# Reordering one decoder layer on eight cores: u groups between the heads' keys, one ring of six pages, eight weight slots, the gated half of the output projection first

## The chip, the cores and the metric

The kernel runs on the 8 cores of one Trainium2 chip, each core working on its own share with no traffic between them. The metric is device time in microseconds (us) of the slowest core. TensorE (PE) does matmuls, VectorE (DVE) and ScalarE (ACT) elementwise work, GpSimd (POOL) a few sums and the gathers of cache pages, SyncE (SP) issues nearly all other transfers. Each engine runs its own list of instructions in order, and they wait for each other by semaphores.

## The reference

One layer of a hybrid decoder: 512 prompt tokens and 8 sample tokens, each sample token with 4096 cached positions in 32 pages. Float32 throughout.

```python
z = rmsnorm(h, g_mix) @ w_in              # 2048 -> q|k|v|u|v_g, 8 groups of 128 columns each
# mixer A: differential attention, 8 heads, two softmax maps, ALiBi bias, causal
w = softmax(s1) - lam * softmax(s2);  o = rmsnorm(w @ v, g_sub) * (1 - lam_init)
# mixer B: gMLP gate in chunks of 128 positions
u = gelu(z_u); gv = rmsnorm(gelu(z_g), g_v); sg = u * (tril(w_s) @ gv + b_s)
h = h + concat([o, sg]) @ w_out           # 2048 -> 2048
h = h + square(relu(rmsnorm(h, g_ffn) @ w_up)) @ w_down     # 2048 -> 8192 -> 2048
h = h + (p @ w_ple_proj) * sigmoid(rmsnorm(h, g_ple) @ w_ple_gate)
y = rmsnorm(h)                            # also returned: new k, v and v_g rows
```

## The kernel before, in words

Each core owns 64 prompt tokens and one sample token (65 columns, TO), and needs keys and values of all 512 prompt tokens and of its sample token's 32 cache pages. Weights stream from HBM as slabs of 128 x 2048 float32 (1.05 MB). SP issues them in the order of their numbers into SBUF slots; `slab(s)` first waits until the slab that held the slot before has been used. The first part of the program has three slots (slab number modulo 3), the second part five.

The first part, by slabs and PSUM groups:
1. **q**: 8 units of 16 matmuls (one slab each, L598), then 4 units of u. Meanwhile the prompt's x arrives in four parts (`x_rest`), is squared, scaled and split into a high and a low part (`x_hi`, `x_lo`).
2. **keys**: per head, 96 matmuls (L614) over 514 columns, in two PSUM banks. Banks alternate, (0,1) and (2,3). The weight slab is first split, in two pieces, into `w_hi` (ACT, L909) and `w_lo` (DVE, L1192), in a ring of three pieces. Between heads PE makes the prompt's scores (L633) and turns the softmax weights of an earlier head (L644). DVE evicts the keys (L1225, L1226), adds bias and takes the maximum, joins the two maps, and scores three cache pages per head (L1265 and L1267).
3. **v_g**: 8 units (L598).
4. **sums**: PE sums the prompt's inputs weighted by attention, 16 tiles `ft` of 4 matmuls from 4 slabs `x_keys` (L653), evicted by DVE into `xv` (L1342). From tile 4 on, value pages are weighed between them (`weigh`, L673): each page is split by ACT (L986) and DVE (L1350) in the same ring of three, 1 or 2 pages per tile, and 2 after each v unit.
5. **v**: 8 units, then the attention result of the sample token is turned, merged and normalised, with the last 4 u units between.

K pages and V pages have a ring of three buffers each, filled by POOL's indirect DMAs (L515).

The second part, "wide", is one stream of 160 slabs: output projection (4 column groups of 4 slabs), up (16 groups of 4), down (4 groups of 16), gate (4 groups of 4). A slab is two pieces. Each is split by ACT (L1029) and DVE (L1461) in the ring of three and multiplied in 6 matmuls (3 products, 2 tiles; L834). Groups alternate between two banks. Work after a group (add to `res`, turn, scale, split) is put on the engines a fixed number of pieces after its end. The wide slots are the three old ones, one that is free after the keys (`weight_slot_keys`), and one that is free at the end of the first part (`weight_slot_sums`).

The order in which DVE, ACT, PE and SP do all this is written out by hand. A DVE instruction that waits holds up all DVE instructions behind it.

Of the kernel before, what the change touches and what calls it, by code (L numbers as in the profile page):

```python
# [18 lines left out]
F32 = mybir.dt.float32  # L19
F32R = mybir.dt.float32r  # L20
# [12 lines left out]
G = 8  # L33
# [33 lines left out]
U_EARLY = G // 2  # L67
Q0 = 0
UA0 = Q0 + H
K0 = UA0 + U_EARLY  # L70
GV0 = K0 + H
X0 = GV0 + G
V0 = X0 + OUTS
UB0 = V0 + H
OUT0 = UB0 + G - U_EARLY
# [6 lines left out]
SLOTS_FIRST, SLOTS = 3, 5  # L82
SLOT_KEYS, SLOT_SUMS = SLOTS_FIRST, SLOTS_FIRST + 1
SECOND_ORDER = (SLOT_KEYS,) + tuple(s % SLOTS_FIRST for s in range(OUT0 - SLOTS_FIRST, OUT0)) + (SLOT_SUMS,)


def slot_of(slab):
    return slab % SLOTS_FIRST if slab < OUT0 else SECOND_ORDER[(slab - OUT0) % SLOTS]
# [12 lines left out]


E_Q, E_UA = 0, H
E_K = E_UA + U_EARLY
E_GV = E_K + H
E_X = E_GV + G
E_V = E_X + KT
E_UB = E_V + H
GROUPS = E_UB + G - U_EARLY
ACC_BANKS = 4  # L110
RING = 3
K_HALF = 258

X_PARTS = 4

# [10 lines left out]

# [6 lines left out]
PIECES = PIECES_PER_SLAB * (SLABS - OUT0)  # L133
# [9 lines left out]
def wide_pieces(e):  # L143
    return PIECES_PER_SLAB * (DOWN_SLABS if WIDE[e][0] == DOWN else OUT_SLABS)


LAST_PIECE, _at = [], -1
for _e in range(len(WIDE)):
    _at += wide_pieces(_e)
    LAST_PIECE.append(_at)  # L150
# [3 lines left out]
def wide_bank(e):  # L154
    return e % 2 * 2

PAGES_SCORED_PER_UNIT = 3  # L160
WEIGH_X, WEIGH_V = (2, 1, 2, 1), 2


def weighed(ft):

    return sum(WEIGH_X[t % SLAB_K] for t in range(SLAB_K, ft + 1))

MIX_PARTS = ((0, H), (H, H + G // 2), (H + G // 2, KT))  # L170
# [8 lines left out]
def up_group(g):  # L179
    return E_UA + g if g < U_EARLY else E_UB + g - U_EARLY  # L180
# [34 lines left out]
def build_layer(nc, t_in, t_out):  # L215
    with ExitStack() as ctx:
# [15 lines left out]
        g_sq = x_mid.again().tensor("g_sq", [P, G, TC])  # L232
        mix = x_mid.tensor("mix", [P, KT, TO])
# [4 lines left out]
        xv = x_mid.again().tensor("xv", [P, KT * XV + H * OWN])  # L238
        x_mid.sub(KT * XV * 4)
# [1406 lines left out]
```

## Time and profile before

| | |
|---|---|
| three runs | 891.1, 897.59 and 928.36 us; median 897.59 |
| the profiled execution, slowest core (6): span | 888.3 us |
| spans of the eight cores in it | 878.3 to 888.3 us |
| PE busy, share of span | 807.2 us, 91% |
| DVE | 636.3 us, 72% |
| ACT | 473.5 us, 53% |
| POOL | 131.6 us, 15% |
| moved by DMA | 257.68 MB, mean 290 GB/s |

The span runs from the first to the last instruction of the core. All moments in this document are us from the span's start. Shares of busy time are means over stages with different limits, so the stages are read one by one: in each, which wait ends last. "PEclk" is the share of TensorE's full clock that was granted.

### The profile page before, as it was taken

The page shows a single profiled execution, that of the slowest core. Times are in us where ns is not written, and L with a number is a line of the kernel's source. Part 1 is how long each engine was busy: PE and PEld are TensorE (multiplying, and loading weights), DVE is VectorE, ACT ScalarE, POOL GpSimd, SP SyncE. Part 2 cuts the span into 40 slices and gives each one's busy share as a digit, 9 for nine tenths or more (in the row PEclk, how much of TensorE's full clock was granted, in tenths as well). Part 3 has the DMA queues.
Part 4 walks back from the last instruction along what each step waited for, and adds up shares of the span by engine and source line. Part 5 has one row for each costly group of instructions (what it writes and reads, how often), then busy time and mean ns, then how long its engine had stood idle before and what let it go on. Part 6 is the DMA issues. An engine that isn't in the chain of part 4 may idle for free.

```text
span 888.3 us, 10686 instructions; the slowest of 8 cores (878.3 to 888.3 us)
## 1 busy us (share of the span) xinstructions
PE 807.2 (91%) x4230; PEld 534.8 (60%) x4230; DVE 636.3 (72%) x697; ACT 473.5 (53%) x547; POOL 131.6 (15%) x115
## 2 busy tenths in 40 slices
PE   4698999998999979869999999999999999999884
PEld 4697999997444758635555555555545545454442
DVE  3823898975755433658888887888778878787785
ACT  3424122131234323447877777777767667676774
POOL 2840322222133420000001111011000000000000
PEclk9898999999999999889999999999999999999998
DMA  8977555679576897899999999999999999999980
GB/s 254 296 227 242 202 200 192 219 256 314 199 258 222 263 309 229 272 323 341 341 347 332 345 338 342 329 344 346 336 338 340 343 338 332 343 342 337 335 313 25
DMA packets 42789, 257.68 MB, mean 290 GB/s; under 512 B 4974, under 2 KB 7166, under 8 KB 16370
## 3 DMA queue, kind: packets, MB, share of 16 engines
q1 hardware_dynamic: 33108, 222.47, 74.2%
q0 software_dynamic: 9632, 34.53, 12.1%
q8 instruction: 33, 0.54, 0.3%
q14 instruction: 16, 0.13, 0.1%
HBM read 255.92 MB, written 1.07 MB: 289 GB/s over the span
## 4 chain that ended last, share of the span: by engine, by line
PE 51%; DMA 30%; DVE 8%; ACT 7%; issue 3%; POOL 0%; SPq 0%; ACTq 0%; DVEq 0%
PE acc L834 23%; DMA weight_slot<-wide 11%; PE acc L614 10%; PE acc L598 8%; DMA weight_slot<-w_in 7%; DVE w_lo L1461 6%; ACT w_hi L1029 5%; DMA v_page<-cache_v,rows 4%; PE acc L653 4%; DMA weight_slot_keys<-wide 4%; DMA weight_slot_sums<-wide 3%; DMA weight_slot<-x_keys 1%; DVE w_lo L1350 1%; PE ps_n L673 1%; PE ps_o L673 1%
## 5 line engine op out<-in xcount | busy, mean ns | idle before, releaser
L1461 DVE TENSOR_TENSOR w_lo<-weight_slot,w_hi 128x1024 fp32r<-128x1024 f32 x192 | 235.8, 1243 | 60.0 <-ACT w_hi L1029 57.2
L1029 ACT ACTIVATE w_hi<-weight_slot 128x1024 fp32r<-128x1024 f32 x192 | 201.5, 1058 | 86.8 <-DMA weight_slot<-wide 48.4
L834 PE MATMUL acc<-w_hi,in_hi 128*65 128x512 f32 x384 | 155.3, 404 | 14.6 <-DVE w_lo L1461 13.6
L834 PE MATMUL acc<-w_lo,in_hi 128*65 128x512 f32 x384 | 151.9, 395 | 0.0
L834 PE MATMUL acc<-w_hi,in_lo 128*65 128x512 f32 x384 | 151.6, 395 | 0.0
L834 PE MATMUL acc<-w_hi,hid_hi 128*65 128x512 f32 x256 | 103.9, 406 | 8.5 <-DVE w_lo L1461 7.8
L598 PE MATMUL acc<-x_chunk,weight_slot 128*128 128x129 f32 x640 | 82.7, 293 | 28.1 <-DMA weight_slot<-w_in 27.5
L834 PE MATMUL acc<-w_hi,hid_lo 128*65 128x512 f32 x256 | 100.6, 393 | 0.0
L834 PE MATMUL acc<-w_lo,hid_hi 128*65 128x512 f32 x256 | 100.6, 393 | 0.0
L598 PEld LDWEIGHTS acc<-x_chunk,weight_slot 128*128 128x128 f32 x640 | 80.7, 208 | 30.1 <-DMA weight_slot<-w_in 14.1
L834 PEld LDWEIGHTS acc<-w_hi,in_hi 128*65 128x65 f32 x384 | 52.2, 136 | 73.4 <-DVE w_lo L1461 38.2
L1461 DVE TENSOR_TENSOR w_lo<-weight_slot_keys,w_hi 128x1024 fp32r<-128x1024 f32 x64 | 78.7, 1243 | 22.7 <-ACT w_hi L1029 22.2
L1461 DVE TENSOR_TENSOR w_lo<-weight_slot_sums,w_hi 128x1024 fp32r<-128x1024 f32 x64 | 78.5, 1244 | 19.4 <-ACT w_hi L1029 18.6
L1029 ACT ACTIVATE w_hi<-weight_slot_keys 128x1024 fp32r<-128x1024 f32 x64 | 67.1, 1057 | 28.5 <-DMA weight_slot_keys<-wide 21.3
L1029 ACT ACTIVATE w_hi<-weight_slot_sums 128x1024 fp32r<-128x1024 f32 x64 | 67.1, 1057 | 26.7 <-DMA weight_slot_sums<-wide 15.5
L834 PEld LDWEIGHTS acc<-w_hi,in_lo 128*65 128x65 f32 x384 | 52.3, 136 | 37.4 <-issue 0.8
L986 ACT ACTIVATE w_hi<-v_page 128x1024 fp32r<-128x1024 f32 x32 | 33.6, 1056 | 68.5 <-DMA v_page<-cache_v,rows 68.5
L834 PEld LDWEIGHTS acc<-w_lo,in_hi 128*65 128x65 f32 x384 | 52.5, 137 | 25.8 <-issue 0.6
L834 PEld LDWEIGHTS acc<-w_hi,hid_hi 128*65 128x65 f32 x256 | 34.5, 135 | 49.4 <-DVE w_lo L1461 25.1
L567 POOL TENSOR_TENSOR relu_sq<-relu 65x512 f32<-65x512 f32 x16 | 23.8, 1485 | 272.5 <-ACT relu L1093 272.5
L1350 DVE TENSOR_TENSOR w_lo<-v_page,w_hi 128x1024 fp32r<-128x1024 f32 x32 | 38.7, 1221 | 33.6 <-ACT w_hi L986 33.4
L653 PE MATMUL acc<-wt,weight_slot 128*128 128x512 f32 x128 | 57.3, 594 | 1.4 <-DMA weight_slot<-x_keys 1.4
(226 smaller groups left out, 1059.7 us busy)
## 6 DMA issues: line engine op xcount, KB each, us to landing
weight_slot<-wide SPq DMA_DIRECT2D x96, 1024.0 KB
weight_slot<-w_in SPq DMA_DIRECT2D x40, 1024.0 KB
weight_slot_keys<-wide SPq DMA_DIRECT2D x32, 1024.0 KB, 11.8
weight_slot_sums<-wide SPq DMA_DIRECT2D x32, 1024.0 KB, 11.8
weight_slot<-x_keys SPq DMA_DIRECT2D x4, 1024.0 KB
x_raw<-x_rest SPq DMA_DIRECT2D x4, 770.0 KB, 16.5
wp<-w_proj SPq DMA_DIRECT2D x1, 2048.0 KB
x_chunk<-x_chunk SPq DMA_DIRECT2D x2, 516.0 KB, 4.6
```

The source lines that it names most:

```text
L567: pool.tensor_tensor(relu_sq[:, j % 2, :], relu[:, j % 2, :], relu[:, j % 2, :], ALU.mult).then_inc(relu_squared, 1)
L598: ins = pe.matmul(acc[:, bank, 0:cols], w[:, k, :], moving(k), start=(k == 0), stop=(k == KT - 1))
L614: ins = pe.matmul(acc[:, bank, 0:b - a], w[:, m % W_RING, at], x[:, k, a:b], start=(k == 0 and w is w_hi and x is x_hi), stop=(k == KT - 1 ...
L653: ins = pe.matmul(acc[:, bank, :], x[:, c, ft % SLAB_K * P:(ft % SLAB_K + 1) * P], wt[:, c, :, :].rearrange("p h n -> p (h n)"), start=(c ...
L673: ins = pe.matmul(bank[0:2 * H, :], probs_two[:, g, i, :, :].rearrange("p a c -> p (a c)"), v[:, (K_PIECES + g) % W_RING, i * BANK:(i + 1) ...
L834: ins = pe.matmul(acc[0:TO, bank, :], x[:, t, :], w[:, (V_PIECES + m) % W_RING, k * BANK:(k + 1) * BANK], start=(t == 0 and x is hi and w ...
L986: act.activation(w_hi[:, (K_PIECES + g) % W_RING, :], v_page[:, g % RING, :], ACT.Copy).then_inc(whi_done, 1)
L1029: act.activation(w_hi[:, m_all % W_RING, :], slot[slot_of(s)][:, at:at + PIECE], ACT.Copy).then_inc(whi_done, 1)
L1350: dve.tensor_tensor(w_lo[:, at, :], v_page[:, g % RING, :], w_hi[:, at, :].bitcast(F32), ALU.subtract).then_inc(wlo_done, 1)
L1461: dve.tensor_tensor(w_lo[:, m_all % W_RING, :], slot[slot_of(s)][:, at:at + PIECE], w_hi[:, m_all % W_RING, :].bitcast(F32), ALU.subtract) ...
```

## The change

- **Order of the first part.** The u units move: unit u of group h now follows the keys of head h, all eight of them. The x parts arrive one slab later, and the first q slab and x_chunk arrive in halves, gains first. `keys(0)` waits for `x_lo` part by part.
- **Banks.** Keys always use banks (0,1), u units banks 2 and 3 in turn.
- **Splitting of key weights.** Between the evictions of heads h-1 and h, DVE and ACT split pieces 2h+2 and 2h+3 (the slab of head h+1), as before; ACT's split of 2h+2 now comes behind the keeping of the keys and the exponents of head h-2, and DVE's behind the maximum of head h-2, and 2h+3 comes behind three page scorings, not one.
- **Pages.** K and V pages share one ring of six (`page`). Four pages are scored per head, not three. POOL's constants no longer wait for the q units.
- **Sums.** All 32 value pages are weighed in the 16 tiles, two per tile (three at tiles 5 and 10), from tile 1 on; none beside the v units.
- **End of the first part.** With no u units left there, the sample token's merge and norm move into the first ten pieces of the output projection, which starts with its gated half (tiles 8 to 15) for all four column groups, in four banks, and then the attention half.
- **Slots.** Three more wide slots in the pages' memory, eight in all; after 40 wide slabs two of them go to `w_proj` (`wp`). SP issues wide slabs 0 and 1 ahead of the v slabs, and 2 to 4 among them.

```diff
-SLOTS_FIRST, SLOTS = 3, 5
+SLOTS_FIRST, SLOTS = 3, 8
-RING = 3
+RING = 6
+    order = [(e, ks) for half in ((2, 3), (0, 1)) for e in range(OUTS) for ks in half]
 def weighed(ft):
-    return sum(WEIGH_X[t % SLAB_K] for t in range(SLAB_K, ft + 1))
+    return min(NPG, 2 * ft + ft // 5) if ft > 0 else 0
 def banks_of(group):
-    if E_K <= group < E_GV:
-        return (0, 1) if (group - E_K) % 2 == 0 else (2, 3)
-    return (group % ACC_BANKS,)
+    if group < E_KU or group >= E_GV:
+        return (group % ACC_BANKS,)
+    h, is_up = (group - E_KU) // 2, (group - E_KU) % 2
+    return (2 + h % 2,) if is_up else (0, 1)
...
 # SP, slab(s)
+                elif KU0 <= held < GV0 and (held - KU0) % 2 == 0:
+                    sp.wait_ge(wlo_done, 2 * ((held - KU0) // 2 + 1))
                 elif held >= 0:
                     sp.wait_ge(group_done, last_group(held) + 1)
...
+            for s in range(6, V0):
                 slab(s)
+            slab(OUT0)
+            slab(OUT0 + 1)
+            for s in range(V0, V0 + 4):
+                slab(s)
+            slab(OUT0 + 2)
+            slab(V0 + 4)
+            slab(OUT0 + 3)
+            slab(V0 + 5)
+            slab(OUT0 + 4)
+            slab(V0 + 6)
+            slab(V0 + 7)
...
 # PE
             for h in range(H):
                 keys(h)
...
                 if h >= 1:
                     scores(h - 1)
+                unit(KU0 + 2 * h + 1, up_group(h), chunk_cols, TC)
                 if h >= 2:
                     turn_weights(h - 2)
...
+            for ft in range(KT):
+                sum_inputs(ft)
+                for g in range(weighed(ft - 1), weighed(ft)):
+                    weigh(g)
...
 # ACT, keys
             for h in range(H):
-                if h < H - 1:
-                    split_key_hi(2 * h + 2)
-                if h >= 2:
-                    exponents(h - 2)
-                if h < H - 1:
+                if 1 <= h and 2 * h + 3 < K_PIECES:
                     split_key_hi(2 * h + 3)
                 keep(h)
+                if h >= 1:
+                    exponents(h - 1)
+                if 2 * h + 4 < K_PIECES:
+                    split_key_hi(2 * h + 4)
...
 # DVE, keys
             for h in range(H):
+                score_pages(1)
+                if 1 <= h and 2 * h + 3 < K_PIECES:
+                    split_key_lo(2 * h + 3)
+                if h >= 1:
+                    score_pages(1)
+                keys(h)
+                if h >= 1:
+                    bias_and_max(h - 1)
+                if 2 * h + 4 < K_PIECES:
+                    split_key_lo(2 * h + 4)
+                up_gates(h)
+                if h >= 1:
+                    join(h - 1)
+                score_pages(1)
                 if h >= 2:
-                    bias_and_max(h - 2)
+                    weights_out(h - 2)
                 score_pages(1)
...
 # DVE, sums
+            for ft in range(KT):
+                sums_out(ft)
+                if ft >= 2:
+                    split_values_lo(weighed(ft - 2) + W_RING, weighed(ft - 1) + W_RING)
...
 # wide, ACT and DVE: pieces after which the sample token's norm is put
+SQUARES_AT, NORMS_AT, ROOTS_AT, SCALED_AT, PARTS_AT = 3, 4, 5, 6, 8
             for m in range(PIECES + LAG):
                 if W_RING <= m < PIECES:
                     split_lo(m)
+                if m == SCALED_AT:
+                    norm_scale()
+                if m == PARTS_AT:
+                    mix_lo(2)
```

On SP, the slabs of heads 0 to 4 stood before as slabs 12 to 16, one row each; each waits for the unit or head three slabs earlier:

```order
L443 DMA weight_slot0_49<-w_in 128x2048 [waits group_done]
L443 DMA weight_slot1_50<-w_in 128x2048 [waits group_done]
L443 DMA weight_slot2_51<-w_in 128x2048 [waits group_done]
L443 DMA weight_slot0_49<-w_in 128x2048 [waits group_done]
L443 DMA weight_slot1_50<-w_in 128x2048 [waits group_done]
```

and now slabs 11 to 16, those of u 1, head 2, u 2, head 3, u 3 and head 4:

```order
L502 DMA weight_slot2_51<-w_in 128x2048 [waits w_lo_done]
L502 DMA weight_slot0_49<-w_in 128x2048 [waits group_done]
L502 DMA weight_slot1_50<-w_in 128x2048 [waits w_lo_done]
L502 DMA weight_slot2_51<-w_in 128x2048 [waits group_done]
L502 DMA weight_slot0_49<-w_in 128x2048 [waits w_lo_done]
L502 DMA weight_slot1_50<-w_in 128x2048 [waits group_done]
```

A head's slab took the slot of the head three earlier; now the slab of head h+2 takes the slot that u unit h uses last, and a u slab that of a head's slab as soon as it is split.

On DVE, from the eviction of head 2's keys on (`k_t`; `w_lo<-weight_slot1` is the split of the first piece of head 4, `page` or `k_page` a cache page being scored), the program had before:

```order
L1225 TENSOR_TENSOR k_t_89<-acc,rstd_102 128x258 [waits s_done,own_kept,group_done]
L1226 TENSOR_TENSOR k_t_89<-acc,rstd_102 128x256
L1192 TENSOR_TENSOR w_lo_91<-weight_slot1_50,w_hi_90 128x1024 [waits w_hi_done]
L1234 ISA sc_81,row_m_116<-ps_s,dist_112 128x512 [waits p_ready,s_done]
L1234 ISA row_m_116 128x1
L1237 TENSOR_SCALAR row_n_117<-row_m_116 128x1 [waits s_left]
L1265 TENSOR_TENSOR k_page_70<-k_page_70,q_all_80 128x1024 [waits k_page_in0]
```

and has now:

```order
L1336 TENSOR_TENSOR k_t_89<-acc,rstd_103 128x258 [waits s_done,own_kept,group_done]
L1337 TENSOR_TENSOR k_t_89<-acc,rstd_103 128x256
L1345 ISA sc_80,row_m_117<-ps_s,dist_113 128x512 [waits p_ready,s_done]
L1345 ISA row_m_117 128x1
L1348 TENSOR_SCALAR row_n_118<-row_m_117 128x1 [waits s_left]
L1296 TENSOR_TENSOR w_lo_91<-weight_slot1_50,w_hi_90 128x1024 [waits w_hi_done]
L1258 TENSOR_TENSOR u_act_104<-acc,rstd_103 128x65 [waits group_done]
L1356 RECIPROCAL row_r_120<-row_l_119 128x1 [waits p_ready]
L1360 TENSOR_SCALAR mix_w_121<-lam_sel_112,row_r_120 128x128 [waits row_r_ready]
L1376 TENSOR_TENSOR page_69<-page_69,q_all_79 128x1024 [waits page_in3]
```

The split of the same piece stands in nearly the same place, behind the eviction and the maximum and in front of u's eviction, the join and the page scorings; what is new is when its slab can have arrived.

On DVE in the sums stage (`xv` is the eviction of a tile, `w_lo<-v_page` or `w_lo<-page` the split of a value page), tiles 5 to 8 before:

```order
L1342 TENSOR_SCALAR xv_60<-acc,gains_98 128x512 [waits group_done]
L1350 TENSOR_TENSOR w_lo_91<-v_page_71,w_hi_90 128x1024 [waits w_hi_done] x2
L1342 TENSOR_SCALAR xv_60<-acc,gains_98 128x512 [waits group_done]
L1350 TENSOR_TENSOR w_lo_91<-v_page_71,w_hi_90 128x1024 [waits w_hi_done]
L1342 TENSOR_SCALAR xv_60<-acc,gains_98 128x512 [waits group_done]
L1350 TENSOR_TENSOR w_lo_91<-v_page_71,w_hi_90 128x1024 [waits w_hi_done] x2
```

and tiles 3 to 6 now:

```order
L1451 TENSOR_SCALAR xv_58<-acc,gains_99 128x512 [waits group_done]
L1459 TENSOR_TENSOR w_lo_91<-page_69,w_hi_90 128x1024 [waits w_hi_done] x2
L1451 TENSOR_SCALAR xv_58<-acc,gains_99 128x512 [waits group_done]
L1459 TENSOR_TENSOR w_lo_91<-page_69,w_hi_90 128x1024 [waits w_hi_done] x2
L1451 TENSOR_SCALAR xv_58<-acc,gains_99 128x512 [waits group_done]
L1459 TENSOR_TENSOR w_lo_91<-page_69,w_hi_90 128x1024 [waits w_hi_done] x2
L1451 TENSOR_SCALAR xv_58<-acc,gains_99 128x512 [waits group_done]
L1459 TENSOR_TENSOR w_lo_91<-page_69,w_hi_90 128x1024 [waits w_hi_done] x3
```

Every tile now carries two or three splits, where before one and two alternated.

## Rows read from the trace of the kernel before

**Rows 1.** Stretches: us, busy (instructions) of PE, PEld, DVE, ACT, POOL, PEclk, DMA share, GB/s
```profile
0.00:81.00 81.00, 55.77 (x400) 53.55 (x400) 36.40 (x43) 28.43 (x40) 35.05 (x37) 0.92 0.88 264
81.00:185.00 104.00, 104.00 (x835) 100.63 (x835) 91.39 (x125) 23.29 (x39) 30.65 (x24) 1.00 0.58 195
185.00:221.20 36.20, 31.91 (x275) 30.78 (x273) 21.81 (x32) 9.64 (x17) 7.54 (x8) 1.00 0.93 314
221.20:346.70 125.50, 119.50 (x547) 69.52 (x547) 63.36 (x90) 41.87 (x47) 34.58 (x30) 0.99 0.74 248
346.70:389.80 43.10, 34.61 (x209) 27.69 (x208) 22.43 (x40) 16.61 (x23) 0.00 (x0) 0.92 0.86 277
389.80:828.00 438.20, 417.03 (x1788) 229.10 (x1788) 356.30 (x320) 315.40 (x337) 23.75 (x16) 0.99 1.00 340
```
**Rows 2.** Chain of waits, 170 to 240: start us, us, what
```profile
171.66 11.53 PE acc L614 x96
183.19 0.86 PE ps_s L633 x2
184.04 0.89 PE ps_t L644 x8
184.93 3.58 PE acc L598 x32
...
197.44 9.36 DMA weight_slot<-w_in
...
210.78 10.26 DMA weight_slot<-x_keys
...
221.18 13.99 PE acc L653 x32
```
**Rows 3.** Chain of waits, 370 to 400
```profile
375.15 14.62 DMA weight_slot_keys<-wide
...
389.79 1.06 ACT w_hi L1029
```
**Rows 4.** Timeline of DVE at the start of the keys: start us, us, engine, instruction
```profile
84.96 2.56 DVE L1214 RECIPROCAL rstd<-rstd 128x385 f32<-128x385 f32 x1
```
**Rows 5.** Timeline of PE: start us, us, instructions, idle before and its releaser
```profile
303.09 3.73 PE L598 MATMUL acc<-xv,weight_slot 128*128 128x130 f32 x32
...
306.57 0.47 PE L673 MATMUL ps_n<-w_hi,probs_two 128*16 128x512 f32 x1
...
308.50 3.73 PE L598 MATMUL acc<-xv,weight_slot 128*128 128x130 f32 x32
...
319.07 0.40 PE L673 MATMUL ps_n<-w_hi,probs_two 128*16 128x512 f32 x1 [1.41 <-DVE w_lo L1350]
...
364.29 6.65 PE L598 MATMUL acc<-xv,weight_slot 128*128 128x129 f32 x32 [3.89 <-DMA weight_slot<-w_in]
```
**Rows 6.** Groups by line, 81 to 221: shapes, count, busy us, mean ns, idle before and releaser
```profile
L1267 DVE TENSOR_REDUCE s_raw<-k_page 128x16 f32<-128x1024 f32 x31 | 37.8, 1220 | 1.1
L1265 DVE TENSOR_TENSOR k_page<-k_page,q_all 128x1024 f32<-128x1024 f32 x31 | 37.8, 1218 | 6.4 <-DMA k_page<-cache_k,rows 6.4
L1192 DVE TENSOR_TENSOR w_lo<-weight_slot,w_hi 128x1024 fp32r<-128x1024 f32 x14 | 17.3, 1238 | 7.7 <-ACT w_hi L909 7.6
L1255 DVE TENSOR_TENSOR wt<-ps_t,rstd_key 128x256 f32<-128x256 f32 x8 | 3.3, 419 | 1.2 <-issue 0.6 <-PE ps_t L644 0.6
L1225 DVE TENSOR_TENSOR k_t<-acc,rstd 128x258 f32<-128x258 f32 x8 | 3.3, 418 | 0.2 <-PE acc L614 0.2
```
**Rows 7.** Groups by line, the whole span
```profile
L1350 DVE TENSOR_TENSOR w_lo<-v_page,w_hi 128x1024 fp32r<-128x1024 f32 x32 | 38.7, 1221 | 33.6 <-ACT w_hi L986 33.4
L1342 DVE TENSOR_SCALAR xv<-acc,gains 128x512 f32<-128x512 f32 x16 | 11.9, 748 | 18.6 <-PE acc L653 18.6
L1470 DVE RECIPROCAL o_rs<-o_rs 128x520 f32<-128x520 f32 x1 | 3.4, 3403 | 1.5 <-ACT o_rs L1046 1.5
```

More of the change, by code:

```diff
@@ L79, with wide_slots @@
 SLABS = OUT0 + 2 * OUTS * OUT_SLABS + UP_OUTS * OUT_SLABS + OUTS * DOWN_SLABS
-SLOTS_FIRST, SLOTS = 3, 5
-SLOT_KEYS, SLOT_SUMS = SLOTS_FIRST, SLOTS_FIRST + 1
-SECOND_ORDER = (SLOT_KEYS,) + tuple(s % SLOTS_FIRST for s in range(OUT0 - SLOTS_FIRST, OUT0)) + (SLOT_SUMS,)
+SLOTS_FIRST, SLOTS = 3, 8
+SLOT_KEYS, SLOT_SUMS, SLOT_PAGES = 3, 4, 5
+PAGE_SLOTS_UNTIL = 40
+def wide_slots():
+    order = [SLOT_KEYS, SLOT_SUMS, SLOT_PAGES, SLOT_PAGES + 1, SLOT_PAGES + 2]
+    order += [s % SLOTS_FIRST for s in range(OUT0 - SLOTS_FIRST, OUT0)]
+    held = list(order)
+    while len(held) < SLABS - OUT0:
+        slot = held[-len(order)]
+        if len(held) >= PAGE_SLOTS_UNTIL and slot in (SLOT_PAGES, SLOT_PAGES + 1):
+            order.remove(slot)
+            slot = held[-len(order)]
+        held.append(slot)
+    return held
+SLOT_OF = [s % SLOTS_FIRST for s in range(OUT0)] + wide_slots()
 def slot_of(slab):
-    return slab % SLOTS_FIRST if slab < OUT0 else SECOND_ORDER[(slab - OUT0) % SLOTS]
+    return SLOT_OF[slab]
 def landed(slab):
@@ L286, in build_layer @@
         x_chunk = o_early.tensor("x_chunk", [P, KT, TC])
+        g_final = o_late.again().tensor("g_final", [TO, D])
         o_all = o_late.tensor("o_all", [P, H, TO])
@@ L452, in _ @@
-            for s in range(1 + X_PARTS, OUT0 - 1):
-                slab(s)
-                if s == V0:
-                    slab(OUT0)
-            sp.wait_ge(k_used, NPG)
-            sp.wait_ge(v_used, NPG)
-            sp.dma_start(wp[:, :, :], t_in["w_proj"]).then_inc(late_in, 16)
-            slab(OUT0 - 1)
-            for s in range(OUT0 + 1, SLABS):
-                slab(s)
-                if slot_of(s) == SLOT_SUMS and s < OUT0 + SLOTS:
+            sp.dma_start(x_chunk[:, half(0), :], t_in["x_chunk"][:, half(0), :]).then_inc(chunk_in[0], 16)
@@ new lines, in _ @@
+            sp.dma_start(slot[0][:, 0:HALF_K * P], slab_source(0)[:, 0:HALF_K * P]).then_inc(first_half_in, 16)
+            sp.dma_start(x_chunk[:, half(1), :], t_in["x_chunk"][:, half(1), :]).then_inc(chunk_in[1], 16)
+            sp.dma_start(slot[0][:, HALF_K * P:], slab_source(0)[:, HALF_K * P:]).then_inc(slab_in[0], 16)
+            slab(1)
+            slab(2)
+            rest(0)
+            slab(3)
+            rest(1)
+            slab(4)
+            rest(2)
+            slab(5)
+            rest(3)
@@ L753, in _ @@
                     ins.then_inc(tail_done, 1)
-                if i == 3:
+                if f == 1 and i == 3:
                     pe.wait_ge(ws_ready, 2)
@@ L975, in _ @@
                            ).then_inc(probs_hi_done, 1)
+            act.wait_ge(gv_gelu, G)
+            act.activation(g_sq[:, :, :], g_act[:, :, :], ACT.Square).then_inc(gv_squared, 1)
             def split_values_hi(first, last):
-                for g in range(first, last):
-                    act.wait_ge(v_in[g % RING], 16 * (g // RING + 1))
+                for g in range(first, min(last, NPG)):
+                    n = NPG + g
+                    act.wait_ge(page_in[n % RING], 16 * (n // RING + 1))
```

656 lines of the change are left out of this document (336 added, 320 removed).

## The prediction

> **What bounds the kernel now.** I read the windows by stage first. From 389.8 to 828 the 16 DMA engines are busy all the time at 340 GB/s [rows 1]. A slab of 1.0486 MB then costs 3.09 us, so 142 slabs fill these 438 us, while PE still has some slack. Extra slots can't speed this stretch: its rate is the DMA's. The 60 us behind it are consumers working off the last slabs, and the change leaves their code alone. So a single moment decides: when the stream of wide slabs becomes saturated. I measure it by the landing of the sixth wide slab, at 389.8, which the chain shows as the 14.62 us transfer with ACT's split behind it [rows 3]. The span ends 888.3 - 389.8 = 498.5 us later, and I keep that.
>
> Ahead of it the limits differ. From 81 to 185 PE is busy 104.0 of 104.0 us and DMA only 0.58 [rows 1]: a head is 11.53 (keys) + 0.86 (scores) + 0.89 (turn) = 13.28 us of PE [rows 2], and DVE is busy 91.4 of the 104. From 185 to 221.2 the DMA limits (0.93, 314 GB/s). From 221.2 to 346.7 PE does the sums, the value pages and part of v, 119.5 of 125.5 us busy. From there to 389.8 PE waits for transfers [rows 1]. The change takes PE work out of the DMA-bound places and puts it in the PE-bound one, and fetches keys and pages earlier. That can only pay if DVE and PE, tightly ordered against each other, don't wait for one another.
>
> **The start.** Eight q slabs, the x parts, x_chunk and the first key slab are 13.7 MB. At 264 GB/s [rows 1] they take 52 us, at 300 (an estimate between 264 and 340) 46; I take 48. With a first split, `keys(0)` starts at 50.4, where before it started at 81.0. It ends, with the sum of squares' spreading of 0.86 us, at 62.8. Now a new gap: keys always use the same two banks, so `keys(1)` needs the eviction of head 0, and this needs the roots. Behind the sum of squares (64.4) come ACT's roots and a table load, DVE's small chain, its reciprocal of 2.56 us [rows 4], one page scoring of 1.22 + 1.22 and two eviction pieces of 0.42 [rows 6]: about 73.9. u 0 keeps PE busy until 68.0, so PE stands for 5.9 us. After such an idle the clock is halved for a while: the unit behind a wait of 3.89 us took 6.65 us [rows 5] where one takes 3.58 [rows 2], so up to 3.0; I take 2.4 for this one. `keys(1)` ends at 73.9 + 11.53 + 2.4 = 87.8.
>
> **The period of the heads.** PE's own work is now 11.53 + 0.86 + 3.57 (a u unit) + 0.89 = 16.85 us [rows 2]. DVE has in one period two splits (2.48), four pages (9.76), eviction (0.83), bias and maximum (0.9), join (0.44), weights (0.42) and u's gate (0.23): 15.1. So neither alone passes 16.85. But the order ties them. The slab of head h+2 now goes to the slot of u h, which PE leaves 0.86 + 3.57 = 4.43 us after the end of `keys(h)`. It lands λ later; ACT splits its first piece (1.06 [rows 3]), DVE too (1.24). This split stands ahead of 12.9 us of DVE work: u's gate, join, pages, weights, the second split and the eviction of head h+1. `keys(h+2)` waits for that eviction, as the banks are the same, and takes 11.53. Two periods are therefore at least 4.43 + λ + 1.06 + 1.24 + 12.9 + 11.53 = 31.2 + λ. For λ the trace has no request onto a half-loaded queue. The lower bound is 3.1, the slab at the full 340 GB/s [rows 1]; the upper is 9.4 to 10.3, the two transfers of the DMA-bound stretch [rows 2]. That gives a period of 17.2, or 20.3 to 20.8. The queue will carry 2 slabs and 4 pages (4.2 MB) in a period, about 225 GB/s, well under 314 and above the 195 of before. So λ lies between the ends, and I take 6: P = 18.6.
>
> By the Trainium skill's page "DMA: Bandwidth & Descriptors", section on the anatomy of one DMA (the gpsimd path), a transfer costs about 2.0 us and its bytes over 436 GB/s, so a slab would be here 4.4 us after its request. That is the price of a transfer alone and for another path than SP's; P would be 17.8 and the heads end 5 us sooner. This trace's 9.36 us [rows 2], under a loaded queue, doesn't agree with it.
>
> From the end of `keys(1)`, six periods lead to 87.8 + 6 × 18.6 = 199.4. PE's slack shows as gaps of 3 to 5 us ahead of every second head (2 × (18.6 - 16.85) = 3.5, more where λ is longer). Three or so will halve the clock, 1.2 each (the lighter half of the 3.0 above): +3.6, 203. Scores, the last u and what it waits for: +5.4, so v_g starts at 208.4. Its eight units, a score and two turns are 8 × 3.57 + 0.86 + 2 × 0.89 = 31.2, and 1.4 for a late slab: the first sum starts at 241.0, against 221.2 before [rows 2].
>
> **The sums.** Sixteen tiles at 3.45 and 32 pages at 0.93 (13.99 for four tiles [rows 2]; two pages in 308.50 - 306.57 = 1.93 [rows 5]), with 3.6 for the turns between them: 88.6. Before, the pages were spread over the v units as well. A tile with two pages is 5.4 us of PE, and DVE needs two splits and one eviction in it, 2 × 1.22 + 0.75 = 3.2 [rows 7], so by busy time there is room. The order again: in a ring of three pieces the second page of a tile is split behind the tile's eviction, which ends 0.75 us after the tile, and then takes 1.22, while PE is through with the first page 0.93 us after the tile. 0.75 + 1.22 - 0.93 = 1.0 us late, in every tile with two pages; the wait of 1.41 us for `w_lo` at 319.07 is of this kind [rows 5]. I count 1.0 in each of the nine plain tiles, 1.2 at tiles 5 and 10, 2.2 at the tiles behind them, and 2 at the start: 17.8. If the splits run ahead after all it is nothing; twice this can't be, since PE's waiting lets DVE catch up. End of the sums: 241.0 + 88.6 + 17.8 = 347.4.
>
> **From the sums to the sixth wide slab.** Now SP has nine slabs from V3 to the sixth wide one still to bring, 9.44 MB. At 277 GB/s [rows 1] it is 34.1 us; since the first is under way I take 33.0. Two things come on top. The merge and norm of the sample token now stand in the first ten wide pieces: its chain on DVE is the reciprocal of 3.40 us [rows 7] with three small ones of 0.43, 0.42 and 0.76 (estimates after the evictions of such size [rows 6, 7]), 5.0 us in which no `w_lo` is made, then about 2 of merging and 3 of ACT between them. For these 10 us the consumers stand; with eight slots filled the DMA stops too, for about half: +5.3. And what isn't fetched by then must be: `w_proj` (2.10 MB), x_tok, g_final and the k and v rows out (0.53 each), 3.69 MB at 340 GB/s, +10.9. The sixth slab, in this reckoning of bytes, lands at 347.4 + 33.0 + 5.3 + 10.9 = 396.6, against 389.8. **Sum: +6.8 us**, a span of 895.1. The profiled execution (888.3) is near the lowest of the three runs (891.1), so I add the shift to the median: 897.6 + 6.8 = 904.4, and forecast 904.
>
> **Rivals.**
> A, neither new wait shows: slabs land in 3 us and splits run ahead. Period 16.85 saves 6 × 1.75 + 3.6 = 14.1, the sums save 17.8: 872. For it speaks the room in both busy times, against it the orders above. 0.17.
> B, one of the two only: 904 - 14 or - 18, about 888. For it speaks that the two are of different stages. 0.18.
> C, slower by more than 2%: the slab of head h+2 lands 9 to 10 us after its request, the period is 20.5 (6 × 1.9 = 11.4 more) and each gap halves the clock at the full 3.0 (3 to 4 us more in the heads, 3 at the sums' start): +18, 922. It decides from a period of 20 on. For it speaks the one duration that the trace has for such a slab, 9.36 [rows 2]; against it the load, 225 GB/s. 0.22.
> D, the earlier start pays in full and the wide stretch starts early with eight full slots: the slots give at most 5 × 3.09 = 15 us, once, and only if consumers could catch up. PE needs about 2.8 of a slab's 3.09 us, 0.3 gained on each: 880. 0.03.
> The forecast: 0.40; its own range is 893 to 914.
>
> The Trainium skill, "TensorE: Matmul & The Clock Gate", section "HAM oscillation", describes a kernel whose waits for transfers leave PE cold at every step. By it the gaps ahead of each second head would each cost the full penalty, which is rival C's clock part; the unit of 6.65 us behind a wait [rows 5] agrees with the rule.
>
> **How the numbers follow.** The range takes in A and C, 872 to 922, and leaves the 2 in 10 beyond. About 2% is what a measurement of this kernel can tell from no change: 879.6 and 915.5. Faster: A and half of D, 0.20 with a little of B. Slower: C, 0.22. The rest, 0.58, within.
>
> **What would show it.** Right: `keys(0)` near 50; PE idle of some 6 us ahead of `keys(1)` by `k_t`; blocks of 96 key matmuls 18 to 19 us apart, every second one waiting for `k_t`, and DVE waiting there for `w_hi`, ACT for a key slab; a wait of 1 us for `w_lo` at the second page of a tile; the sums ending near 347; DMA below 1.00 for one short stretch in the first wide pieces. Wrong: a period of 16.85 (A or B) or above 20 (C); sums of 89 us (A or B); 498.5 us no longer between the sixth slab's equivalent and the end, if the wide stretch moves at another rate than 340 GB/s.

## The result and the profile after

The changed kernel took 956.21 us (median of 4 runs, 932.55 to 970.98), the kernel before beside it 895.37. The ratio is 1.048, with a 95% interval of 1.037 to 1.059: slower by more than 2%. Measured once more it was 1.040 (1.027 to 1.053). In some executions the cores of a die show a lower clock and take longer; the medians hold those too, the ratios don't.

The profiled execution of after has a span of 941.3 us on core 6, where the prediction had 895.1. The stretches of core 6, cut at the events (first key matmul, last key matmul, first sum, end of the sums, first wide matmul), answer to [rows 1]; the columns are the same:

```profile
0.00:60.60 60.60, 35.59 (x258) 34.27 (x258) 33.58 (x32) 23.70 (x30) 30.97 (x32) 0.94 0.83 241
60.60:217.80 157.20, 139.28 (x1059) 134.05 (x1060) 105.63 (x143) 25.28 (x42) 46.02 (x38) 0.93 0.69 225
217.80:259.20 41.40, 38.42 (x317) 37.30 (x317) 15.95 (x33) 8.91 (x21) 3.94 (x4) 0.96 0.77 252
259.20:371.00 111.80, 95.14 (x292) 40.21 (x292) 55.42 (x70) 42.93 (x49) 33.46 (x26) 0.97 0.56 189
371.00:415.10 44.10, 36.09 (x272) 35.22 (x270) 6.27 (x30) 4.74 (x7) 0.00 (x0) 0.86 0.74 249
415.10:450.00 34.90, 29.00 (x103) 16.26 (x104) 26.50 (x31) 18.99 (x21) 0.00 (x0) 0.78 0.81 277
450.00:600.00 150.00, 146.14 (x612) 84.44 (x611) 123.47 (x116) 109.25 (x124) 13.55 (x9) 0.87 0.96 312
600.00:880.00 280.00, 268.99 (x1136) 145.44 (x1135) 224.41 (x197) 195.86 (x204) 10.52 (x7) 1.00 1.00 339
```

In the heads PE is busy 139 of 157 us, and no engine takes the rest: it is waits. In the sums PE is busy 95 of 111.8, and the DMA engines, which should have been carrying weights ahead, stand at 0.56. Only from 600 on does the stream run at 339 GB/s.

What PE waited for, by the waits of after (us in total, times, longest):

```profile
PE acc L687 <- DMA weight_slot<-w_in: 32.0, 10, 13.2
PE acc L921 <- DVE w_lo L1549: 26.6, 41, 4.2
PE acc L707 <- DVE k_t L1337: 17.8, 5, 5.4
PE ps_n L774 <- DVE w_lo L1459: 16.5, 14, 2.0
```

and what it waited for in the kernel before:

```profile
PE acc L598 <- DMA weight_slot<-w_in: 31.4, 10, 13.0
PE acc L834 <- DVE w_lo L1461: 21.4, 47, 1.3
PE ps_n L673 <- DVE w_lo L1350: 5.9, 4, 3.1
```

The third wait of after, for `k_t`, is new, and the fourth is nearly three times as large as its like before (5.9 us): the keys wait for the eviction of the head before, the value pages for their low parts. Each is a chain. For the heads, from u unit 1 (behind the keys of head 1) to the keys of head 3, and on in the same way to those of head 5 (chain of waits: start us, us, what):

```profile
99.38 3.59 PE acc L687 x32
102.98 7.71 DMA weight_slot<-w_in
110.72 1.07 ACT w_hi L998
...
113.57 1.15 DVE page L1376
114.74 1.22 DVE s_raw L1378
...
120.73 1.13 DVE w_lo L1296
121.86 1.15 DVE page L1376
...
124.97 14.14 PE acc L707 x96
139.12 0.86 PE ps_s L734 x2
139.97 3.59 PE acc L687 x32
143.58 6.32 DMA weight_slot<-w_in
...
164.56 13.23 PE acc L707 x96
```

The u unit ends at 102.98 and frees the slot, the slab of head 3 lands 7.7 us later, ACT splits it, and only then do DVE's page scorings begin. Head 3 starts at 124.97, head 5 at 164.56: 39.6 us for two heads, 19.8 each. The 96 key matmuls take 13.2 to 14.1 us where they took 11.53 [rows 2], since the clock is at the lower of its two levels (1.2 of 2.4 GHz) for a while behind each gap: behind the gap ahead of head 3 the granted clock is 0.50 from 124 to 128, 0.71 from 128 to 132 and 1.00 from 132 on.

For the sums, in the same chain, one tile with its two pages:

```profile
268.20 3.45 PE acc L754 x8
271.68 0.75 DVE xv L1451
272.43 1.14 DVE w_lo L1459
273.61 0.64 PE ps_n L774 x2
274.25 0.46 PE ps_o L774 x2
274.71 3.45 PE acc L754 x8
```

The eviction and the split behind it stand between two pages; PE is idle for 1.05 of these 1.9 us (it weighs the first page meanwhile). A tile takes 6.5 us.

### The profile page after: what moved, and what is told of

Read it like the earlier page. It is cut to its first block, busy times and chain, and to the rows that moved or that the text cites. A ratio compares the mean times of both kernels' runs of the same rounds, so it can differ in the third digit from the quotient of the medians.

```text
span 941.3 us, 10682 instructions; the slowest of 8 cores (915.1 to 941.3 us)
## 1 busy us (share of the span) xinstructions
PE 834.1 (89%) x4230; PEld 551.2 (59%) x4230; DVE 636.7 (68%) x697; ACT 468.6 (50%) x543; POOL 138.5 (15%) x115
## 3 DMA queue, kind: packets, MB, share of 16 engines
q0 software_dynamic: 9632, 34.53, 11.5%
## 4 chain that ended last, share of the span: by engine, by line
PE 50%; DMA 28%; DVE 13%; ACT 5%; issue 3%; SPq 0%; DVEq 0%; ACTq 0%
PE acc L921 24%; DMA weight_slot<-wide 9%; PE acc L687 8%; DMA weight_slot<-w_in 8%; PE acc L707 7%; PE acc L754 6%; DMA weight_slot_keys<-wide 5%; DVE w_lo L1549 5%; DMA weight_slot_pages<-wide 5%; ACT w_hi L1128 3%; DVE w_lo L1459 2%; DVE page L1376 2%; DMA x_chunk<-x_chunk 1%; PE ps_n L774 1%; DVE s_raw L1378 1%
## 5 line engine op out<-in xcount | busy, mean ns | idle before, releaser
L1549 DVE TENSOR_TENSOR w_lo<-weight_slot,w_hi 128x1024 fp32r<-128x1024 f32 x148 | 180.8, 1241 | 44.2 <-ACT w_hi L1128 43.0
L1128 ACT ACTIVATE w_hi<-weight_slot 128x1024 fp32r<-128x1024 f32 x148 | 155.1, 1058 | 66.6 <-DMA weight_slot<-wide 35.7
L687 PEld LDWEIGHTS acc<-x_chunk,weight_slot 128*128 128x128 f32 x768 | 94.5, 203 | 32.0 <-issue 29.0
L1549 DVE TENSOR_TENSOR w_lo<-weight_slot_pages,w_hi 128x1024 fp32r<-128x1024 f32 x72 | 88.7, 1243 | 27.0 <-ACT w_hi L1128 26.6
L1128 ACT ACTIVATE w_hi<-weight_slot_pages 128x1024 fp32r<-128x1024 f32 x72 | 75.2, 1057 | 33.2 <-PE acc L921 18.0
L1549 DVE TENSOR_TENSOR w_lo<-weight_slot_keys,w_hi 128x1024 fp32r<-128x1024 f32 x50 | 62.0, 1251 | 17.0 <-ACT w_hi L1128 16.7
L707 PE MATMUL acc<-x_hi,w_hi 128*128 128x258 f32 (+1 forms) x256 | 56.0, 302 | 19.0 <-DVE k_t L1337 17.8
L1549 DVE TENSOR_TENSOR w_lo<-weight_slot_sums,w_hi 128x1024 fp32r<-128x1024 f32 x50 | 61.8, 1248 | 10.0 <-ACT w_hi L1128 9.4
L1081 ACT ACTIVATE w_hi<-page 128x1024 fp32r<-128x1024 f32 x32 | 33.6, 1056 | 60.9 <-PE ps_o L774 59.4
L1128 ACT ACTIVATE w_hi<-weight_slot_keys 128x1024 fp32r<-128x1024 f32 x50 | 52.5, 1057 | 22.8 <-DMA weight_slot_keys<-wide 13.3
L921 PEld LDWEIGHTS acc<-w_hi,hid_hi 128*65 128x65 f32 x256 | 34.5, 135 | 48.3 <-DVE w_lo L1549 22.8
```

Source lines behind the costliest of these rows:

```text
L687: ins = pe.matmul(acc[:, bank, 0:cols], w[:, k, :], moving(k), start=(k == 0), stop=(k == KT - 1))
L707: ins = pe.matmul(acc[:, bank, 0:b - a], w[:, m % W_RING, at], x[:, k, a:b], start=(k == 0 and w is w_hi and x is x_hi), stop=(k == KT - 1 ...
L921: ins = pe.matmul(acc[0:TO, bank, :], x[:, t, :], w[:, (V_PIECES + m) % W_RING, k * BANK:(k + 1) * BANK], start=(m == FIRST_PIECE[e] and k ...
L1081: act.activation(w_hi[:, (K_PIECES + g) % W_RING, :], page[:, n % RING, :], ACT.Copy).then_inc(whi_done, 1)
L1128: act.activation(w_hi[:, m_all % W_RING, :], slot[slot_of(s)][:, at:at + PIECE], ACT.Copy).then_inc(whi_done, 1)
L1549: dve.tensor_tensor(w_lo[:, m_all % W_RING, :], slot[slot_of(s)][:, at:at + PIECE], w_hi[:, m_all % W_RING, :].bitcast(F32), ALU.subtract) ...
```

## The yardstick of the experiments

Cores differ: some wait longer for their first slabs, and in several profiled executions pairs of cores show a granted clock of 0.81 for 100 us and more. So moments are means over those of the eight cores whose mean clock over the span is above 0.96 (N of them), read from PE's timeline; the last column is from the first wide matmul to the end of the span.

| kernel | N | first keys | keys end | sums start | sums end | first wide | span | behind it |
|---|---|---|---|---|---|---|---|---|
| before | 8 | 78.4 | 180.9 | 219.5 | | 367.4 | 882.8 | 515.4 |
| changed, run again | 8 | 58.6 | 215.6 | 254.6 | 363.6 | 405.2 | 919.4 | 514.2 |
| e1: sums' order | 4 | 59.0 | 216.9 | 255.6 | 344.0 | 383.2 | 897.0 | 513.8 |
| e2: keys' order | 6 | 55.8 | 194.3 | 232.2 | 341.7 | 383.3 | 897.0 | 513.7 |
| e3: both | 4 | 58.9 | 197.2 | 235.8 | 323.8 | 365.4 | 880.4 | 514.9 |
| e4: and v first | 4 | 57.0 | 196.3 | 234.4 | 322.9 | 357.4 | 874.4 | 516.9 |
| e5: and roots early | 8 | 57.2 | 187.2 | 225.8 | 313.7 | 348.3 | 863.8 | 515.5 |
| e6: e4, five slots | 8 | 58.3 | 196.9 | 236.2 | 325.3 | 359.9 | 882.1 | 522.2 |
| e8: e5, five slots | 8 | 57.9 | 188.8 | 227.5 | 315.5 | 350.1 | 870.5 | 520.4 |
| e7: e5, norm late | 8 | 58.0 | 188.1 | 225.7 | 313.7 | 348.4 | 864.1 | 515.7 |

(In the kernel before, sums and v overlap with the pages, so that the sums' end isn't comparable. Here "sums end" is the last matmul of the last tile; its pages and, in e0, their wait follow.) The last column hardly moves with the order of the first part. So the moment of the first wide matmul decides; what a run gains there it gains at the end, to within 3 us as long as there are eight slots (513.7 to 516.9).

Each row is one execution, and they come from different chips (e1 to e4 from one, the changed kernel again, e5 and e6 from a second, e8, e7 and e5 once more from a third). Two things speak for comparing them all the same. Over all executions, the cores whose clock is above 0.96 take 878.5, 879.0 and 878.5 us on average with the kernel before on these three chips. And the same average is 917.3 us for the changed kernel, 896.0 for e1, 900.3 for e2, 879.7 for e3, 873.8 for e4, 864.6 and 865.0 for the two measurements of e5, 879.2 for e6, 870.6 for e8 and 863.6 for e7, so only e2 and the kernel before are over 3 us away from their rows (3.3 and 4.3). The median of 900.20 us for the kernel before, beside e1 to e4, is no such yardstick, as every execution in it has a pair of cores with a mean clock below 0.96.

## The changed kernel again

> The changed kernel once more, unchanged, beside the other runs of this batch, since the one measurement of it comes from another job than the experiments. If the experiments' gains are real it stays 4 to 6% above the kernel before, and its heads start every 20 us, its sums take 109 to 111 us.

It took 927.54 us (median, 924.70 to 954.77), the kernel before 899.55. The heads and the sums are as in the first profile, and the first wide matmul comes 37.8 us later than before, the end 36.6. The first measurement's 941.3 us on core 6 has 7 us more behind the first wide matmul (526.2, against 519.6 on core 0), because core 6 had the clock of 0.81 from 450 to 550 and PE was then busy all the time (first core 0, then core 6; columns as in [rows 1]):

```profile
450.00:550.00 100.00, 97.03 (x436) 54.69 (x435) 88.24 (x86) 78.84 (x92) 8.87 (x6) 1.00 1.00 339
```
```profile
450.00:550.00 100.00, 100.00 (x407) 58.36 (x406) 82.91 (x81) 73.55 (x85) 7.53 (x5) 0.81 0.96 315
```

This part of the loss is not the change's; about 37 us are.

## e1: the order in the sums

```diff
             for ft in range(KT):
-                sums_out(ft)
                 if ft >= 2:
                     split_values_lo(weighed(ft - 2) + W_RING, weighed(ft - 1) + W_RING)
+                sums_out(ft)
```

> The changed kernel with one edit: in the sums stage VectorE splits the value pages of a tile ahead of that tile's eviction, not behind it. Theory (the order of eviction and split makes TensorE wait 1.1 to 1.2 us for the second page of each tile): the waits for w_lo in the sums go, the stage shrinks from 111.8 us on core 6 to about 92, and the kernel ends about 18 us earlier than the changed kernel (some 938 where that has 956). Rival (the bytes still to come set the end): the sums get shorter by as much, but PE then waits as much longer for the slabs of v, and the end moves by less than 5 us.

907.36 us (median, 904.84 to 909.50), the kernel before 900.20 beside it. The sums of the changed kernel shrink from 109.0 to 88.4 us, and the first wide matmul comes 22.0 us earlier than in the changed kernel run again, the end 22.4. The rival falls: nothing is given back at v. On a core at full clock PE now has no gap at all in the sums (core 5, the whole stage, then two tiles of its chain):

```profile
246.90:335.80 88.90, 88.87 (x293) 39.95 (x292) 56.20 (x69) 41.75 (x49) 32.76 (x26) 1.00 0.68 233
```
```profile
278.80 3.43 PE acc L754 x8
282.23 0.45 PE ps_n L774 x2
282.69 0.47 PE ps_o L774 x2
283.16 0.46 PE ps_n L774 x2
283.62 0.46 PE ps_o L774 x2
284.08 3.43 PE acc L754 x8
```

A tile takes 5.28 us where it took 6.5. The stall was worth 21 us, and it came from the order of two lines, not from a lack of DVE time.

## e2: the order in the heads

```diff
                 score_pages(1)
-                if 1 <= h and 2 * h + 3 < K_PIECES:
-                    split_key_lo(2 * h + 3)
                 if h >= 1:
                     score_pages(1)
+                if 1 <= h and 2 * h + 3 < K_PIECES:
+                    split_key_lo(2 * h + 2)
+                    split_key_lo(2 * h + 3)
                 keys(h)
                 if h >= 1:
                     bias_and_max(h - 1)
-                if 2 * h + 4 < K_PIECES:
-                    split_key_lo(2 * h + 4)
                 up_gates(h)
```

> The changed kernel with one edit: VectorE splits the first piece of head h+2's key weights not in front of u's gate, the join and three page scorings, but behind them, next to the second piece, just ahead of the eviction of head h+1. Theory (the late slab holds up everything behind the split on VectorE): with the slab landing 13.4 us after keys(h) ends there is now time, the period of the heads falls from 20.2 to about 16.9, the half-clocked stretches at the start of heads 3, 5 and 7 go, and the keys end 18 to 22 us earlier after the same start. Rival (keys always take the same two banks, so the next head waits for the eviction whatever the order): the period stays at 19 or more, and the time changes by less than 5 us.

924.90 us (median, 921.78 to 975.57). That is hardly less than the changed kernel, because cores 0 and 1 set the time, with a clock of 0.81 in the heads; on the six other cores the keys take 138.5 us from first to last where the changed kernel takes 157.0, and the first wide matmul comes 21.9 us earlier, of which 2.8 are an earlier start. Core 6 shows the heads without a gap:

```profile
96.12 11.51 PE acc L707 x96
107.63 0.86 PE ps_s L734 x2
108.49 3.57 PE acc L687 x32
112.06 0.89 PE ps_t L745 x8
112.95 11.53 PE acc L707 x96
```
```profile
PE acc L707 <- DVE k_t L1337: 5.4, 1, 5.4
```

The period is 16.83, PE's own work. The same two banks are used as before, so the rival falls: what held the eviction up was the late slab's split standing ahead of 13 us of other DVE work. The one wait for `k_t` that is left, 5.4 us, is that ahead of the keys of head 1. On core 0, at 0.83 on average, the same code has PE busy for 95.0 of 95.0 us and needs 19.2 per head:

```profile
105.00:200.00 95.00, 95.00 (x696) 92.10 (x695) 71.16 (x96) 15.40 (x25) 30.53 (x20) 0.83 0.74 222
```

## e3 and e4: both, and the slabs of v first

> Both edits together (splits ahead of the eviction in the sums; the first key piece split late). If the two stalls add up, the first wide matmul comes 36 to 40 us earlier than in the changed kernel and the kernel ends 35 us earlier, near 920, still above the kernel before because the start of the wide stream stands still for the slabs of v and the norm. If the stream of slabs is the limit behind the sums, it gains no more than the better one of the two alone, 18 to 20 us.

897.11 us (median, 896.35 to 904.72), the kernel before 900.20. The first wide matmul comes 39.8 us earlier than in the changed kernel, so the two stalls add up nearly in full. (Alone the edits gave 22.0 and 21.9, but e2 also started 2.8 us earlier. Counted from the first keys on, they gave 22.4 and 19.1, and both together 40.1.) With both gone the changed kernel is level with the one before: first wide matmul at 365.4 against 367.4. "Near 920" in the expectation had taken the first measurement as its base.

e4 then asks for the slabs of v together:

```diff
-            for s in range(V0, V0 + 4):
+            for s in range(V0, V0 + 8):
                 slab(s)
             slab(OUT0 + 2)
-            slab(V0 + 4)
             slab(OUT0 + 3)
-            slab(V0 + 5)
             slab(OUT0 + 4)
-            slab(V0 + 6)
-            slab(V0 + 7)
```

> Both edits, and SyncE asks for all slabs of v ahead of wide slabs 2 to 4, not mixed with them. Theory (the last slabs of v come late because wide slabs stand between them: 15.5 us for one of them): v ends 6 to 10 us earlier, and the end comes 4 to 8 us earlier than with both edits alone. Rival (the same bytes must come before the stream can run, in whatever order): the end moves by less than 2 us, since PE waits for wide slabs 2 to 4 where it waited for those of v.

898.57 us (median, 890.99 to 917.30; cores at 0.81 again set the time). On the four cores at full clock the first wide matmul follows the last sum after 34.5 us, not 41.6. These 7.1 us are what the order of the slabs is worth; with sums that end 0.9 earlier it comes 8.0 us earlier, and behind it 2.0 are given back. In e3 PE waited for a slab of v (core 5), in e4 it runs through (core 5):

```profile
345.28 15.00 DMA weight_slot<-w_in
360.28 0.14 issue
360.41 9.07 PE acc L687 x64
```
```profile
327.70 7.14 PE acc L683 x64
334.85 1.87 PE ps_n L861 x16
336.72 21.67 PE acc L683 x192
```

So the order in which the same bytes come matters while the consumers still wait for particular ones of them. Of the gain of 8, 6 arrive at the end of the span.

## e5: the roots early

```diff
 # PE: the prompt's sum of squares ahead of keys(0), not behind it
-                keys(h)
                 if h == 0:
...
                     ins.then_inc(ss_done, 1)
+                keys(h)
 # ACT: the two roots ahead of split_key_hi(2); DVE: both reciprocals ahead of split_key_lo(2),
 # lambda's chain behind the eviction of head 0
```

> Both edits and the slabs of v first, and in addition the prompt's sum of squares ahead of the keys of head 0 on TensorE, ScalarE's roots ahead of the third key piece, VectorE's reciprocals ahead of it too, and lambda's small chain behind the eviction of head 0. Theory (the wait of 5.4 us ahead of the keys of head 1 and its half-clocked start of some 2.5 us come from the roots and the reciprocal standing behind the keys of head 0): keys of head 1 start about 18 us after those of head 0, not 24, without a half-clocked stretch, everything behind is 6 to 8 us earlier, the end too. Rival (the start is bound by the slabs of the first keys and u): the second head waits for its slab as long, and the end moves by less than 2 us.

874.45 us (median, 871.68 to 936.00), the kernel before 899.55: ratio 0.980 (0.962 to 0.998). Run once more: 875.62 against 898.34, ratio 0.981 (0.969 to 0.993). Keys of head 1 now start 17 to 19 us after those of head 0 (core 6: 59.1 and 76.4), not 24 to 25.5, the keys end 9.1 us earlier than in e4, and so do the first wide matmul and, by 10.6, the end. That is more than expected. From head 0 to head 1 the heads gain 7.3 us on average, the gap, and from head 1 to head 2 another 2.1 (18.3 to 16.2), the half clock behind it. This version is faster than both kernels; that it is so by 2% or more than the one before isn't shown, as both intervals reach beyond 0.98.

> The version with all four edits (splits ahead of the evictions in the sums; first key piece split late; slabs of v first; roots early) once more, as the yardstick of the two variants beside it. Expected: 1.5 to 3% faster than the kernel before, its first wide matmul 17 to 20 us earlier than there.

## e6 and e8: five slots

The pages' memory takes no wide slab (`order = [SLOT_KEYS, SLOT_SUMS]` in `wide_slots`, and `w_proj` is asked for at the same place of the stream).

> Both edits and the slabs of v first, but with five wide slots, not eight (the pages' memory takes no wide slab; w_proj is loaded at the same place of the stream as before). Theory (the stream runs at 340 GB/s whatever the slots, and a slot only pays where the transfers would stand still): up to three slabs less are ready when the wide matmuls start, 3 times 3.09 us, of which the waiting of the first pieces hides a part: 3 to 9 us later at the end. Rival A (the three slots bring nothing, since all is bound by bytes before and after): within 2 us. Rival B (eight slots carry the stream over the gaps behind each group too): more than 12 us later.

887.96 us (median, 884.90 to 954.97), beside the kernel before at 899.55.

> All four edits, but five wide slots. If the three more slots are worth what the stretch between the first wide matmul and the end showed before (522.2 us with five, 516.9 with eight), it ends 4 to 7 us later than with eight. If that difference was only from another chip, within 2 us.

880.34 us (median, 876.57 to 896.82), beside 875.62 of e5 on the same chip. Behind the first wide matmul five slots need 520.4 and 522.2 us, eight 515.5 to 516.9 with the slabs of v first. The windows show where: from 350 to 400, on core 1 of e8 and on core 1 of e7 (eight slots),

```profile
350.00:400.00 50.00, 41.47 (x175) 24.08 (x174) 39.72 (x46) 30.78 (x34) 0.00 (x0) 0.93 0.88 290
```
```profile
350.00:400.00 50.00, 41.10 (x171) 23.13 (x172) 41.36 (x47) 31.30 (x35) 0.00 (x0) 0.93 1.01 331
```

PE does the same work in both; the stream stands still for an eighth of the time with five slots. (331 - 290) GB/s over 50 us is 2.05 MB, 6.0 us at 340 GB/s. From 400 to 450 both run at 343. e7 also has the norm later, but e5 run again, which differs from e8 in the slots alone, shows the same: the mean over the eight cores is 292 GB/s in e8, 332 in e5 run again and 333 in e7. So three more slots are worth 5 us, once, at the start of the stream, and nothing later.

## e7: the norm later, and b1: the kernel before with the sums' order

```diff
-SQUARES_AT, NORMS_AT, ROOTS_AT, SCALED_AT, PARTS_AT = 3, 4, 5, 6, 8
+SQUARES_AT, NORMS_AT, ROOTS_AT, SCALED_AT, PARTS_AT = 8, 9, 10, 11, 13
```

> All four edits, and the sample token's norm (squares, sums, roots, VectorE's reciprocal of 3.4 us, the scaling) placed behind wide pieces 8 to 13, not 3 to 8. Theory (VectorE's 5 us without a split stop TensorE and, with all slots full, the transfers, wherever they stand): within 2 us. Rival (it is the nearness to the start, when everything is full, that makes it cost): 3 to 6 us earlier at the end.

871.95 us (median, 871.25 to 873.27), ratio 0.979 (0.971 to 0.988) to the kernel before. Behind the first wide matmul 515.7 us, e5 had 515.5 and, run again, 515.8 (six cores): the place of the norm is worth nothing that these runs can tell. Its cost isn't shown to be nothing: a version without those 5 us on DVE was not tried.

> The kernel before with the one edit of the sums (VectorE splits the value pages ahead of the tile's eviction). There only every second tile has two pages, and TensorE waits 5.9 us in all for w_lo. If that order is a cost of its own wherever it stands, the sums and v shrink by 3 to 6 us, and since slabs are late behind it (3.9 us at v, 14.6 us for the sixth wide slab), the end comes only 0 to 4 us earlier. Rival: splits now wait for pages and delay the evictions, and it gets slower.

892.30 us (median, 882.72 to 898.53) beside 898.34, where the kernel before has 884.62 to 908.77: no difference that can be told. On the six cores at full clock the first wide matmul moves by 0.9 us. Where a tile has two pages only every second time, PE's wait is small, and the slabs are late behind it anyway.

## Why the prediction was wrong

Forecast: 904 us, within 2%; measured 956, slower by 4.8% and, again, by 4.0%. The mechanisms of both stalls were named and shown right; the sum (+6.8 us, where the change cost about 37) came out some 30 us too low, and the chance of "slower" (0.22) with it. Two steps failed: the start, which left out the work queued on PE, and the stretch behind the sums, which counted bytes and not the order in which PE needs them. On core 6 of the profiled execution the forecast is missed by 941.3 - 895.1 = 46.2 us: 10.3 at the start, 4.6 in the heads, 3.4 at v_g, 5.4 in the sums and 22.6 behind them. Step by step, on that core:

- **The start: wrong.** `keys(0)` was to start at 50.4, 48 us of transfers and a split. PE's last wait for a transfer did end at 50.3. But it was for the slab of the seventh q unit, and then PE had still two q units to do, 9.0 us with part of them at the lower clock (two at full clock are 7.1). DVE's split of the first key piece stood behind the eviction of the last one, 1.15 us more, and `keys(0)` started at 60.65. The step took the landing of the slab for the start, and left out the units queued ahead on PE. 10.3 us, carried through to the end.
- **The gap ahead of `keys(1)`: right.** 5.9 and 2.4 of half clock forecast, 5.4 and 2.3 measured; the cause as forecast, by e5.
- **The period of the heads: the mechanism right, the size 1.2 to 1.5 us short.** P = (31.2 + λ)/2 with λ = 6 gave 18.6. λ was 7.7, 6.3 and 7.6 us in the chain, and each pair of heads paid 1.7 to 2.6 us for its half clock, where I had 1.2: (31.2 + 7.2 + 2)/2 = 20.2, and 19.8 to 20.2 were measured. From the first keys to the last: 157.2 against 152.6. e2 shows the tie by taking it away.
- **The landing time of a slab.** It took 6.3 to 7.7 us in this stage, with the queue at 225 GB/s, below the 9.36 us of the DMA-bound stretch [rows 2]. By the Trainium skill ("DMA: Bandwidth & Descriptors", the anatomy of one DMA, the gpsimd path) it would have been 4.4 us, an estimate from its fit; this trace is above that.
- **v_g: nearly right.** 38.0 us from the keys' end to the first sum forecast, 41.4 measured on core 6; over the cores it is 39.0 against 38.6 before.
- **The sums: the mechanism right, the size nearly.** 17.8 us of stalls and 106.4 in all forecast; e1 takes away 20.6, and core 6 took 111.8. The waits for `w_lo` were 16.5 us, so this term was nearly right. PE's own work was short: 88.6 forecast and 95.1 measured, where core 5 of e1 has 88.9. About 3 us of this, an estimate, are the stretch from 335 to 345, whose granted clock was 0.68; and a tile was 6.5 us, where my working has 3.45 + 1.86 + 1.0 = 6.3. (The rows named for 3.45 give 13.99 / 4 = 3.50; 3.45 is what was measured.) There were 14 such waits, so DVE didn't catch up as the working had thought possible.
- **Behind the sums: wrong.** "Since the first is under way I take 33.0" counted nine slabs as one stream. PE needs those of v first, and they stood behind wide slabs 2 to 4: one of them took 15.5 us to land, and the first wide matmul came 44 us after the sums. e4 shows that 7.1 us of this were the order of SP. And the transfers stood still for 0.26 of the stretch to 415.1 and 0.19 of that to 450, 11.5 and 6.6 us, where I had 5.3 in all. (From 371 to 450 SP waited 40.4 us for PE and 29.3 for `w_lo` to free slots.) Together, and with the clock of 0.81 on core 6, which cost about 7, 22.6 us between the end of the sums and the end of the span.
- **"Extra slots can't speed this stretch": half right.** With eight slots the stretch behind the first wide matmul keeps its length (514 to 517 us) whatever precedes it. But rival D's slots are worth 5 us at its start, as the pair e5 and e8 shows; they just can't pay for 37. (Rival D has PE at about 2.8 us for a slab; 417.03 us of 438.2 [rows 1] are 2.94 of each 3.09.)

The sixth slab was a poor yardstick. Its landing can come early while the consumers stand and the stream then stops; I patched this with bytes "still owed". The first wide matmul needs no patch: in every kernel of the table the end follows 514 to 522 us later.

Rival C was the nearest, slower by more than 2%, but for its reason (slabs 9 to 10 us late) only in part: λ stayed below 8. The measured price of the half clock, 1.7 to 2.6 us a gap, lies between its 3.0 and my 1.2, and the two steps that failed (the start and the stretch of v) weren't in any of the rivals. Behind each gap 96 key matmuls took 13.2 to 14.1 us, and 11.5 where e2 leaves none. This agrees with what the Trainium skill says of waits that leave PE cold each time ("TensorE: Matmul & The Clock Gate", HAM oscillation).

## What to carry to other kernels

When work is moved ahead of a point, follow every engine's queue up to that point, and not only the transfer that was the last to arrive; the first matmul comes when both are through. In an engine's order, an instruction that waits for a transfer or for another engine belongs behind all work that doesn't need it and ahead of the work that someone else waits for: three such moves, of two to some twenty lines each, and slabs asked for in the order in which they are needed turned 4% slower into about 2% faster here (ratios 0.979 to 0.981). And slots pay for themselves only where the stream would otherwise stand still: 5 us once, in a stream that afterwards runs at its limit with either number.

## What the hardware showed

In many executions, of both kernels, cores of one die showed a granted clock of 0.81 for long stretches. In the profiled ones it came on two or on all four cores of a die: in after, from 450 to 550, cores 6 and 7 had 0.81 and cores 4 and 5 had 1.00, all four with PE busy 97% or more. Mostly it lay in the heads, from about 50 to 190 (after: cores 2 and 3; e1 and e3: 0 to 3; e2: 0 and 1; e4: 2, 3, 6 and 7).

What it costs depends on the stage. In the heads, limited by PE, a head took 19.2 us and not 16.85. In the wide stream, limited by transfers, 100 us of it cost about 7. It is dearer where a whole die has it nearly throughout. In the executions in which four cores had a mean clock between 0.80 and 0.86, these cores took 923 to 944 us with the kernel before, 953 to 969 with the changed one and 916 to 934 with e5, where cores above 0.96 take 878.5, 917 and 865. So nothing here shows that the changed kernel suffers more from it than the one before, though it has more of its work in the heads. What sets this clock stays open; no run here separates it.
